# A four-layer encoder on one core: three modulation vectors made in the delta layer, pooling's pieces in blocks of four, the second chunk's lows of y on GpSimd

### What does this kernel compute?

```python
def reference(x, c, ada_w, ada_b, norm_w, ...):          # x: 1 x 2048 x 1024, float32
    cond = jax.nn.silu(c)
    for layer in range(DEPTH):                            # 4 layers
        mod = cond @ ada_w[layer] + ada_b[layer]          # 1024 -> 3 x 1024
        shift, scale, gate = jnp.split(mod[:, None, :], 3, axis=-1)
        h = rms_norm(x, norm_w[layer]) * (1.0 + scale) + shift
        # mixer: 0 RG-LRU, 1 gated delta rule, 2 causal pooling, 3 window attention
        y = mixer(h, ...)
        x = x + gate * y
    return rms_norm(x, final_norm_w)
```

### Which lines change?

Three parts:

- The three vectors (48 pieces) are no longer made in the residual phase behind layer 0. They are made in the delta layer's second loop, half 0, units 8 to 15, six pieces a unit. The ring has five places, in buffers of that phase that are free by then, and two sums lie in another one.
- In pooling (half 0) the 64 pieces are taken four at a time, twice a chunk between the steps of the chunk's two tiles, not seven at a time behind a chunk's steps. Eight slots of eight take the place of ten slots of seven.
- In each residual phase the four low parts of y of the second chunk with even index, which VectorE subtracted, are subtracted by GpSimd, which subtracted the four odd ones.

```diff
 def residual_phase(core, A, half, layer, depth):
-        elif half == 0 and layer == 0 and depth > 2:
-            late = Modulation(core, ctx, A, [(1, GATE), (2, SHIFT), (2, SCALE)], tag, core.bank[3], CH, 6, 2)
...
-                if late and j == 3:
-                    core.fence(sp)
-                    late.load(sp, 0, 6)
-                if late and j > 3:
-                    late.load(sp, 4 * j - 10, 4 * j - 6)
...
-                if late and j >= 6 and j % 2 == 0:
-                    late.reduce(pe, (j - 6) // 2)
...
-                if not ingest and c + 1 < NCH and d % 2 == 0:
-                    core.lower_y(dve, nc.vector, c + 1, [d])
...
-                if late and 3 <= j <= 14:
-                    late.accumulate(dve, 4 * (j - 3), 4 * (j - 2))
...
-                if not ingest and c + 1 < NCH and d % 2:
+                if not ingest and c + 1 < NCH:
                     core.lower_y(pool, nc.gpsimd, c + 1, [d])

 def dn_project_phase(core, A, half):
+        late = None
+        if half == 0 and A["ada_w"].shape[0] > 2:
+            flat_x, flat_ab = (t[:, :, :].rearrange("p a b -> p (a b)") for t in (X, Ab))
+            places = [k_sq[:, :], sq[:, :], eq[:, :], flat_x[:, 0:CH], flat_x[:, CH:2 * CH]]
+            late = Modulation(core, ctx, A, [(1, GATE), (2, SHIFT), (2, SCALE)], tag, bank[3], CH, 5, 2, places,
+                              [flat_ab[:, 0:CH], flat_ab[:, CH:2 * CH]])
...
     # SyncE, second loop, at the head of unit u
+                if late and u == LATE_FROM:
+                    sp.wait_ge(s_xst, 64)
+                    sp.wait_ge(s_ks, UNITS)
+                    sp.wait_ge(s_sum, UNITS)
+                    sp.wait_ge(s_qe, UNITS)
+                if late and u >= LATE_FROM:
+                    late.load(sp, max(0, 6 * (u - LATE_FROM) - 1), 6 * (u - LATE_FROM) + 5)
...
     # SyncE, behind the loop
+            if late:
+                late.load(sp, 6 * (UNITS - LATE_FROM) - 1, late.pieces)
...
     # TensorE, at the end of unit u, and behind the loop
+                for t in range(len(late.blocks) if late else 0):
+                    if u == LATE_FROM + (KT * t + KT - 1) // 6 + 1:
+                        late.reduce(pe, t)
+            if late:
+                late.reduce(pe, len(late.blocks) - 1)
             v_rows(UNITS - 1)
...
     # VectorE, at the end of unit u
+                if late and u == LATE_FROM:
+                    dve.wait_ge(s_xst, 64)
+                if late and u >= LATE_FROM:
+                    late.accumulate(dve, 6 * (u - LATE_FROM), 6 * (u - LATE_FROM) + 6)
             level(UNITS - 1)
             level(UNITS)
+            if late:
+                late.finish(dve)
...
+LATE_FROM = 8

 def pool_phase(core, A, half):
-            per = -(-ada.pieces // (4 * (NG - 1) - GT))
+            per = 4 * GT
...
-                    if ada and 0 < g < NG - 1:
-                        ada.accumulate(dve, per * (4 * g + c - GT), per * (4 * g + c - GT + 1))
+                        if ada and 0 < g < NG - 1:
+                            at = per * (4 * g + c - GT) + 4 * t
+                            ada.accumulate(dve, at, at + 4)
...
-                    if ada and g < NG - 1:
-                        ada.accumulate(dve, per * (4 * g + c), per * (4 * g + 1 + c))
+                        if ada and g < NG - 1:
+                            at = per * (4 * g + c) + 4 * o
+                            ada.accumulate(dve, at, at + 4)
```

More of the change, by code:

```diff
@@ L264, with __init__ @@
 class Modulation:
-    def __init__(self, core, ctx, A, jobs, tag, bank, cols, bufs, accs=1, places=None):
+    def __init__(self, core, ctx, A, jobs, tag, bank, cols, bufs, accs=1, places=None, sums=None):
         self.nc, self.core, self.jobs, self.bank = core.nc, core, jobs, bank
@@ L274, in __init__ @@
         self.bufs = len(self.piece)
-        self.acc = [core.sb(f"{tag}_ada_sums{i}", [P, cols], F32, ctx) for i in range(accs)]
+        self.acc = sums or [core.sb(f"{tag}_ada_sums{i}", [P, cols], F32, ctx)[:, :] for i in range(accs)]
         self.loaded = [core.sem(f"{tag}_ada_loaded{i}") for i in range(self.bufs)]
@@ L298, in accumulate @@
                     dve.wait_ge(self.summed, t - len(self.acc) + 1)
-                ins = V.tensor_scalar(acc[:, :], piece, cond[:, 0:1], None, op0=ALU.mult)
+                ins = V.tensor_scalar(acc, piece, cond[:, 0:1], None, op0=ALU.mult)
             else:
                 dve.wait_ge(self.used, m)
-                ins = V.scalar_tensor_tensor(acc[:, :], piece, cond[:, k:k + 1], acc[:, :],
+                ins = V.scalar_tensor_tensor(acc, piece, cond[:, k:k + 1], acc,
                                              op0=ALU.mult, op1=ALU.add)
@@ L584, in residual_phase @@
         s_hi = core.sem(f"{tag}_h_rounded")
-        ada, late = None, None
+        ada = None
         if half == 0 and ingest:
@@ L733, in _ @@
                 core.sum_last = lambda: sum_squares(NCH - 1)
-            if late:
-                late.reduce(pe, 5)
             pe.wait_ge(s_x, len(steps) - 1)
@@ L846, in _ @@
                     norm_dve(dve, 0, k)
-            if late:
-                late.finish(dve)
             for k in range(0 if final else KT):
```

### What does the profiler show before the change?

How to read it: one execution, slowest core, us unless ns; L and a number is a source line. 1 busy time by engine, 2 the same in 40 slices (tenths; PEclk the granted TensorE clock), 3 DMA queues, 4 the chain that set the end, 5 groups by cost and what they waited for, 6 DMA issues and landing times.

```text
span 3517.2 us, 50463 instructions
## 1 busy us (share of the span) xinstructions
PE 3361.2 (96%) x19519; PEld 2725.7 (77%) x19519; DVE 2368.0 (67%) x3804; ACT 1508.4 (43%) x2637; POOL 964.9 (27%) x495
## 2 busy tenths in 40 slices
PE   6998899899999999999989999999998999999998
PEld 3776688777887777888867777887778877788877
DVE  5888889763467776556566767996535664666555
ACT  4665365333344124322466665653333431342234
POOL 1004233211243125222510043431112422432243
PEclk8999999999999999999989999999999999999999
DMA  4434455444752533111231122554448321221112
GB/s 173 134 113 142 117 147 150 123 110 134 255 183 78 167 102 89 51 37 31 73 131 56 47 73 78 165 137 117 127 117 335 100 61 45 70 73 37 37 49 102
DMA packets 569020, 383.91 MB, mean 109 GB/s; under 512 B 67802, under 2 KB 522445, under 8 KB 568781
## 3 DMA queue, kind: packets, MB, share of 16 engines
q1 hardware_dynamic: 568781, 380.68, 35.9%
HBM read 299.01 MB, written 80.54 MB: 108 GB/s over the span
## 4 chain that ended last, share of the span: by engine, by line
PE 73%; DVE 14%; DMA 3%; issue 3%; ACT 3%; SPq 1%; POOL 1%; PEldq 0%; ACTq 0%; DVEq 0%; PEld 0%; POOLq 0%
PE bank L236 54%; DVE dnp_conv L1920 3%; PE bank L255 2%; DVE dnp_diag_term L1998 2%; PE bank L2452 1%; DVE dnp_diag_inv L2001 1%; PE bank L2661 1%; DVE h_lo L759 1%; PE bank L2702 1%; PE bank L2688 1%; PE bank L2220 1%; PE bank L1605 1%; POOL w_lo L218 1%; DVE res_ada_sums L302 1%; DVE res_h L747 1%
## 5 line engine op out<-in xcount | busy, mean ns | idle before, releaser
L236 PE MATMUL bank<-h_hi,w_hi 128*128 128x512 f32 x3488 | 1417.4, 406 | 34.3 <-DVE pool_silu L2543 8.7
L236 PE MATMUL bank<-h_hi,w_lo 128*128 128x512 f32 x3488 | 1369.4, 393 | 0.0
L236 PE MATMUL bank<-h_lo,w_hi 128*128 128x512 f32 x3488 | 1368.4, 392 | 0.0
L218 POOL TENSOR_TENSOR w_lo<-w_raw,w_hi 128x1024 fp32r<-128x1024 f32 x262 | 654.0, 2497 | 1370.4 <-ACT w_hi L209 1369.8
L236 PEld LDWEIGHTS bank<-h_hi,w_hi 128*128 128x128 f32 x3488 | 660.7, 189 | 200.3 <-issue 34.6
L236 PEld LDWEIGHTS bank<-h_lo,w_hi 128*128 128x128 f32 x3488 | 661.7, 190 | 141.5 <-issue 12.4
L236 PEld LDWEIGHTS bank<-h_hi,w_lo 128*128 128x128 f32 x3488 | 660.2, 189 | 143.2
L209 ACT ACTIVATE w_hi<-w_raw 128x1024 fp32r<-128x1024 f32 x292 | 307.4, 1053 | 355.0 <-PE bank L236 229.8
L1920 DVE SCALAR_TENSOR_TENSOR dnp_conv<-dnp_raw,dn_conv_w,dnp_conv 128x512 f32<-128x512 f32 x288 | 270.7, 940 | 221.9 <-ACT dnp_conv L1742 214.7
L127 POOL TENSOR_TENSOR h_lo<-y,h_hi 128x512 fp32r<-128x512 f32 x72 | 111.4, 1559 | 506.6 <-ACT h_hi L118 506.1
L786 DVE TENSOR_TENSOR res_sq_total<-res_sq_total,res_sq 128x512 f32<-128x512 f32 x140 | 151.2, 1080 | 52.3 <-ACT res_sq L911 51.1
(11 more groups left out here) (336 smaller groups left out, 4824.8 us busy)
## 6 DMA issues: line engine op xcount, KB each, us to landing
dnr_in<-dn_planes SPq DMA_DIRECT2D x112, 512.0 KB, 7.0
dn_planes<-y SPq DMA_DIRECT2D x192, 256.0 KB, 2.5
w_raw<-in_dn_w_in SPq DMA_DIRECT2D x64, 512.0 KB, 4.4
w_raw<-in_swa_w_in SPq DMA_DIRECT2D x36, 512.0 KB, 3.6
w_raw<-in_rg_w_in SPq DMA_DIRECT2D x32, 512.0 KB, 4.4
w_raw<-in_rg_w_out SPq DMA_DIRECT2D x32, 512.0 KB, 3.6
w_raw<-in_dn_w_out SPq DMA_DIRECT2D x32, 512.0 KB, 3.4
w_raw<-in_pool_w_in SPq DMA_DIRECT2D x32, 512.0 KB, 4.2
```

What stands on the lines that cost most here:

```text
L218: alu.tensor_tensor(self.lo[j % SLOTS][:, :, :], self.raw[j % 2][:, :, :], self.hi[j % SLOTS][:, :, :].bitcast(F32), ALU.subtract).then_in ...
L236: ins = self.nc.tensor.matmul(out, w[slot][:, k, :], x[:, k, cols], start=(k == 0 and n == 0), stop=(k == KT - 1 and n == 2))
```

### What were the times without the change?

| what | value |
|---|---|
| median of three runs | 3517.0 us |
| profiled execution, its own time | 3518.98 us |
| its span | 3517.2 us |
| PE busy | 3361.2 us (96%) |
| DVE busy | 2368.0 us (67%) |
| ACT busy | 1508.4 us (43%) |
| POOL busy | 964.9 us (27%) |
| chain that ended last | PE 73%, DVE 14%, DMA 3% |
| PE waited in pooling for DVE `pool_silu` L2543 | 8.7 us, two waits, 4.4 the longest |
| DVE waited in pooling for DMA of the pieces, before L302 | 17.4 us, 19 waits |

### Did it help?

Change in run time: +0.6%.

The changed kernel takes 3538.14 us (median of four runs, 3534.5 to 3539.42), the kernel before 3516.56 us beside it. The ratio is 1.006 with a 95% interval of 1.0047 to 1.0072: 0.6% slower.

A forecast was written before the change was run, and what follows sets the result against it. VectorE was taken to pace the residual phase, and TensorE the delta loop until a circle of waits through VectorE, SyncE and DMA replaced it. 3517 - 29 + 33 - 2 = 3519 us, range 3496 to 3537 us.

The forecast's parts named there:

- The residual phase gives 29 us back: Residual phase behind layer 0, half 0, paced by VectorE: moving the 48 pieces away returns nearly all of 29 us.
- The unit becomes a circle through VectorE, SyncE and DMA: Delta layer's second loop: the late sixth piece makes a unit about 18 us, 4 us more, seven times, 28 us lost.
- The loop's other work fits: Delta layer's second loop: six additions would fit VectorE's 6.8 us idle before its convolution, were the pieces present.
- 5 us at the end of the loop: End of the delta layer's second loop: TensorE's last reduction stands before the v rows, 5 us lost.
- Pooling gives 2 us: Pooling: smaller blocks let the ring refill, giving back 2 us of TensorE's 8.7.
- GpSimd has room for the lows: nothing: Low parts of y moved to GpSimd: it has room for them, so the time changes by nothing.
- the slower way: Delta loop: 12 MB more traffic lengthens the stores' landing by 2 us a unit, giving 3535 us.

### Why the time rose, where hardly any change was forecast

The main cause is a circle in the delta layer's second loop. A unit has six pieces and the ring five places, so the sixth piece is loaded at the head of SyncE's next unit, behind loads that wait for a store, which waits for zs, the block that VectorE finishes in each unit; and VectorE can't begin the next unit before that piece is added. The unit went from 14.2 to 20.0 us and the delta stage from 597.1 to 644.2 us. With a sixth place in the ring, and the same pieces, additions and reductions, the kernel took 3512.8 us where the kernel before took 3515.0 us beside it: 2.2 us faster in place of 21.6 us slower, so 24 us of the loss were this order. The delta stage was then still 24 us longer than before the change, and 13 us of that came from the pieces' traffic (with 42 of the 48 transfers left out, 3500.2 us).

The forecast was 3519 us, and 3538.1 us lies 1 us above its range. The miss lies in the move of the three vectors: it was forecast to lose 33 us and to give 29 back, 4 us slower in all, and with the move alone the kernel was 21.8 us slower. The other two parts missed by about 7 us each, in opposite directions. Point by point:

- *The residual phase gives 29 us back.* Right: 126.8 to 94.5 us, 32 us.
- *The unit becomes a circle through VectorE, SyncE and DMA.* Right in its mechanism, and its size is the step that failed: it was reckoned at 18 us a unit, so 4 us more seven times, 28 us. It was 20.0 us: seven steps from zs to zs took 139.7 us in place of 99.3 us, 40 us more. A third of the 12 us that were missing is the reckoning itself: its terms add up to 18.6 us, not 18. The rest shows when the timeline is followed through the seven units. From the end of zs to the end of the gram load's issue 9.4 us pass on average, where 9.2 were reckoned with the weight load; from there to the convolution, with the sixth piece's landing and addition, 4.8 us, where 4.1 were reckoned (the piece took 3.0 to 5.0 us from issue to its addition, 3.7 on average, and 3.1 had been taken from the residual phase); from the convolution to the end of the next zs 5.7 us, where 5.3 were reckoned. The units differ much: 8, 9 and 11 take 22 us, the others 18 to 19. In unit 8 the store of the inverse lands only 7.5 us after its issue, close behind five pieces; in units 9 and 11 zs waits 2 and 1.4 us for its store, behind a weight load.
- *The loop's other work fits.* Not in the sum at all was the granted clock of TensorE. The stretch from the first to the last zs of units 8 to 15 (window, its length, busy time and instructions of TensorE, its weight loads, VectorE, ScalarE and GpSimd, granted clock, DMA share, GB/s), first before, then after the change, then with a sixth place, then with a sixth place and 42 transfers left out:

```profile
810.98:910.27 99.29, 97.78 (x786) 78.39 (x786) 36.50 (x79) 33.62 (x63) 18.00 (x7) 1.00 0.45 120
```

```profile
779.27:918.92 139.65, 113.31 (x819) 91.76 (x818) 73.42 (x121) 33.13 (x63) 18.40 (x7) 0.87 0.57 172
```

```profile
778.31:895.32 117.01, 107.73 (x819) 87.11 (x818) 71.97 (x121) 33.59 (x63) 18.37 (x7) 0.94 0.68 202
```

```profile
779.04:883.05 104.01, 101.37 (x819) 81.97 (x818) 69.65 (x121) 33.59 (x63) 18.58 (x7) 1.00 0.46 128
```

On TensorE the 40 us are 25 us more idle time and 16 us more busy time. Of the latter, 12 us are a lower clock: the same 819 instructions take 113.3 us at 0.87, a mix of 2.4 and 1.2 GHz, and 101.4 us at 1.00. In units 8, 9, 11 and 13 TensorE is idle for 5 to 8 us each, waiting for VectorE's copies; in 10, 12 and 14, which follow such idle time, it is busy throughout at 0.79 to 0.83. One of these after the change:

```profile
864.00:882.00 18.00, 18.00 (x124) 14.72 (x123) 8.99 (x18) 4.75 (x9) 2.59 (x1) 0.82 0.49 153
```

There TensorE, not VectorE, has no idle time left. How much of the 12 us a full clock would give back is not shown: where VectorE sets the pace, faster matmuls only wait longer.
- *5 us at the end of the loop.* The term was of the right kind and a little small; the last reduction waited 4.6 us ahead of the last levels, and from the last zs to the end of the stage 122.2 us passed in place of 114.4. With six places and the last reduction taken behind the last levels, the traces show 3 us back there.
- *Pooling gives 2 us.* Wrong in its sign: 4.7 us slower with this part alone. The claim was that smaller blocks let the ring refill. They don't, with three places: the load of a block's fourth piece is issued only when its first has been used, so the fourth waits in each block. VectorE after the change, one block and the gates (L2554) that follow:

```profile
1211.04 2.46 DVE L302 SCALAR_TENSOR_TENSOR pool_ada_sums<-pool_ada,vectors,pool_ada_sums 128x512 f32<-128x512 f32 x3
...
1214.52 0.75 DVE L302 SCALAR_TENSOR_TENSOR pool_ada_sums<-pool_ada,vectors,pool_ada_sums 128x512 f32<-128x512 f32 x1 [1.02 <-DMA pool_ada<-in_ada_w]
...
1215.18 1.28 DVE L2554 SCALAR_TENSOR_TENSOR pool_silu<-pool_silu,bank 128x512 f32<-128x512 f32 x2
```

VectorE's waits for the pieces in pooling are 16.8 us in 15 waits for 16 blocks, where they were 17.4 us in 19:

```profile
DVE pool_ada_sums L302 <- DMA pool_ada<-in_ada_w: 16.8, 15, 1.7
```

The blocks save next to nothing, and eight slots of eight put 16 pieces ahead of a group's gates where ten slots of seven put 14. TensorE's wait for the gates grew from 8.7 to 13.7 us. That the two pieces more are the reason is read from the program; no kernel with smaller slots shows it.

- *GpSimd has room for the lows: nothing.* It had room, and more came of it: 6.6 us faster with this part alone.

The prediction named the slower way, traffic that makes the stores land 2 us later, with 3535 us. That the time came near it is luck, for it came by another road: in the changed kernel the store of the inverse landed in 3.1 us in the median (4.0 before), and late in unit 8 above all. Its landing after the change, least, median and longest us from issue:

```profile
DMA to landing us min/median/max: 2.6/3.1/7.5
```

With six places, where that store is issued close behind six pieces in every unit, it landed in 6.6 us in the median, and there the transfers cost 13 us.

### What carries over to other kernels?

When work is moved into an idle stretch of one engine, count the places of its ring against the pieces of a step, and follow in program order what stands ahead of the one that doesn't fit: a load behind a wait that depends on the very engine it feeds makes a circle, and its length, not the engine's idle time, can become the new pace. Here the same additions cost 24 us less with one more place. With r places only r pieces are ahead of the engine, so a block of r + 1 waits for its last one, however small the blocks are (here 15 waits in 16 blocks of four, with three places). And look at what the waits do to the other engine: TensorE's clock fell after its idle time, and units in which it never waited became longer too.

### What did the runs show of the hardware?

A transfer's landing depends on what is issued around it. In the delta layer's second loop the store of the inverse (256 KB) landed in 4.0 us in the median before, in 6.6 us with six pieces of 256 KB loaded just ahead of it, and in 3.5 us when all but the first six were left out. The Trainium skill, DMA: Bandwidth & Descriptors, Latency and other measured facts, says that most of a transfer's fixed cost is the access to HBM and that it grows with HBM's load; the runs agree with it in direction, though they can't tell this cost from the transfers' own queueing.

VectorE's work on a piece was stretched where it began while GpSimd was at work. The timeline of the kernel after, both engines:

```profile
804.75 2.69 POOL L218 TENSOR_TENSOR w_lo<-w_raw,w_hi 128x1024 fp32r<-128x1024 f32 x1 [0.96 <-ACT w_hi L209]
...
805.11 2.62 DVE L299 TENSOR_SCALAR dnp_diag_in<-dnp_diag_inv,vectors 128x512 f32<-128x512 f32 x1
```

The multiplication of a piece, 0.49 us elsewhere in the loop (at 783.34 us), takes 2.62 us where it begins while GpSimd is subtracting (804.75 to 807.44), and it ends 0.3 us behind GpSimd. The Trainium skill, SBUF — State Buffer, Who interferes with whom, says that the two share a pair of ports, and that in VectorE's two-port modes, which such a multiplication can enter, the one that issues first holds the pair for its whole instruction while the other is blocked. The trace agrees for this pair of instructions.

The subtraction of a low part of y took longer on VectorE than on GpSimd where both did it, in the kernel before (count, then least, median and longest ns):

```profile
L127 POOL TENSOR_TENSOR h_lo<-y,h_hi x72: 1267/1660/2337, 271.6 to 3460.5; 128x512 fp32r<-128x512 f32 x72
...
L127 DVE TENSOR_TENSOR h_lo<-y,h_hi x56: 673/2225/2482, 274.3 to 3452.7; 128x512 fp32r<-128x512 f32 x56
```

That is 2225 ns in the median against 1660 ns; why VectorE takes longer was not tested. With all of the second chunk's given to GpSimd, and nothing else changed, the kernel was 6.6 us faster.
